# Order of VectorE's two tasks in the combines of a two-layer MoE decoder step

**Profiler page.** The page is one execution under the profiler, slowest core; times in us unless marked ns, Lnnn a source line. Parts: engine busy times, 40 slices in busy tenths (PEclk is TensorE's granted clock), DMA queues, the critical chain, the costliest instruction groups (busy, mean ns, idle before and its releaser), DMA issues.

```text
span 1923.4 us, 24287 instructions
## 1 busy us (share of the span) xinstructions
PE 1720.5 (89%) x9648; PEld 1255.8 (65%) x9648; DVE 779.0 (40%) x1690; ACT 372.5 (19%) x614; POOL 192.1 (10%) x294
## 2 busy tenths in 40 slices
PE   5999999997969997799979999999998997889983
PEld 2777777774748886677753654645636775778863
DVE  1234344445252110666665654555554114221104
ACT  3212222222031111311121121311311002111111
POOL 0000000000011222000003003021040000122110
PEclk9999899998979999899979998999999998899996
DMA  8444444444238998411117319155082122679923
GB/s 347 156 154 145 143 154 154 154 155 187 75 115 282 381 364 312 168 56 55 50 54 266 146 44 343 34 180 225 22 321 91 66 68 91 206 263 370 365 88 148
DMA packets 95843, 336.49 MB, mean 175 GB/s; under 512 B 15824, under 2 KB 15824, under 8 KB 94976
## 3 DMA queue, kind: packets, MB, share of 16 engines
q1 hardware_dynamic: 63648, 234.13, 34.2%
q0 software_dynamic: 32096, 100.96, 14.2%
HBM read 281.78 MB, written 70.03 MB: 183 GB/s over the span
## 4 chain that ended last, share of the span: by engine, by line
PE 78%; DVE 9%; DMA 6%; ACT 3%; issue 2%; POOL 1%; DVEq 0%; SPq 0%; POOLq 0%; ACTq 0%
PE ps L582 30%; PE ps L905 13%; PE ps L911 6%; PE ps L696 4%; PE ps L594 3%; PE ps L1205 2%; PE ps L1126 2%; PE ps L604 2%; PE ps L917 2%; DMA out_mc_s<-ring 2%; DMA ring<-in_c 2%; PE ps L1178 2%; PE ps L1161 1%; PE ps L1151 1%; DMA arena<-y_rows 1%
## 5 line engine op out<-in xcount | busy, mean ns | idle before, releaser
L582 PE MATMUL ps<-hT,ring 128*128 128x288 f32 x1792 | 464.5, 420 | 15.2 <-ACT hT L1277 9.9
L582 PEld LDWEIGHTS ps<-hT,ring 128*128 128x128 f32 x1792 | 350.7, 197 | 121.6 <-issue 13.8
L905 PEld LDWEIGHTS ps<-arena,ring 128*128 128x128 f32 x2048 | 240.1, 196 | 21.0 <-issue 14.4
L905 PE MATMUL ps<-arena,ring 128*128 128x128 f32 x2048 | 241.3, 280 | 6.6 <-DVE arena L1900 5.3
L582 PE MATMUL ps<-arena,ring 128*128 128x288 f32 x768 | 188.4, 409 | 3.4 <-DVE arena L2298 3.4
L582 PEld LDWEIGHTS ps<-arena,ring 128*128 128x128 f32 x768 | 146.8, 191 | 44.6 <-DVE arena L2298 3.9
L1907 DVE TENSOR_TENSOR arena<-ps,arena 128x128 f32<-128x128 f32 x64 | 18.6, 291 | 283.6 <-ACT arena L1396 283.6
L911 PE MATMUL ps<-ring,arena 128*128 128x512 f32 x256 | 114.8, 592 | 0.0
L911 PEld LDWEIGHTS ps<-ring,arena 128*128 128x128 f32 x256 | 46.3, 190 | 46.9 <-issue 46.9
L696 PE MATMUL ps<-ring,hT 128*128 128x128 f32 (+1 forms) x640 | 73.7, 275 | 1.0 <-DVE arena L1733 1.0
L696 PEld LDWEIGHTS ps<-ring,hT 128*128 128x128 f32 (+1 forms) x640 | 71.7, 181 | 2.9 <-DVE arena L1733 1.9
(11 more groups left out here) (420 smaller groups left out, 2166.5 us busy)
## 6 DMA issues: line engine op xcount, KB each, us to landing
ring<-in_wstream SPq DMA_DIRECT2D x376, 512.0 KB, 5.7
ring<-in_c SPq DMA_DIRECT2D x32, 512.0 KB, 6.7
arena<-in_c SPq DMA_DIRECT2D x32, 512.0 KB, 7.2
out_mc_s<-arena POOLq DMA_DIRECT2D x64, 256.0 KB, 5.8
out_mc_s<-ring POOLq DMA_DIRECT2D x64, 256.0 KB, 6.4
arena<-in_wstream POOLq DMA_DIRECT2D x24, 512.0 KB, 9.5
arena<-y_rows POOLq DMA_DIRECT2D x8, 1024.0 KB, 8.3
arena<-in_hg POOLq DMA_DIRECT2D x8, 512.0 KB, 4.1
```

What stands on the lines that cost most here:

```text
L582: mm = pe.matmul(ps[:, 2 * p + half, 0:TH], ring[:, r, c * P:(c + 1) * P], rhs(k)[:, TH * half:TH * (half + 1)], start=(k == 0), stop=(k = ...
L905: mm = pe.matmul(ps[:, n // 2, P * (n % 2):P * (n % 2 + 1)], w[:, P * c:P * (c + 1)], rows[:, c, :], start=(c == 0), stop=(c == DC - 1))
```

**Starting point.**

| what | value |
|---|---|
| median of 3 runs | 1926.96 us (1925.49 to 1933.54) |
| profiled execution, its own time | 1926.25 us |
| profiled execution, its span | 1923.4 us |
| TensorE busy | 1720.5 us, 89% of the span |
| VectorE busy | 779.0 us, 40% |
| ScalarE busy | 372.5 us, 19% |
| chain that ended last | TensorE 78%, VectorE 9%, DMA 6%, ScalarE 3% |

**Computes.**

```
out = jnp.einsum('nef,efd->nd', hid * combine[..., None].astype(hid.dtype), w2)
...
x = x + g2 * hier_moe(h, ...)
...
h = rmsnorm(x, p['norm_g'][l, 0]) * (1 + sc1) + sh1     # next layer
...
y = rmsnorm(x, p['final_g'])                            # after the last layer
```

**Modification.** In both combines (the function is called for each layer) VectorE adds the rows of a block only after it has finished the block before. Until now it added the rows of block j + 1 before it finished block j. The instructions and their waits are the same ones; only their order on VectorE differs.

```diff
-                rows_added(0)
                 for j in range(TJ):
-                    if j + 1 < TJ:
-                        rows_added(j + 1)
+                    rows_added(j)
                     dve.wait_ge(s["comb_full"].sem, TJ * layer + j + 1)
```

**Forecast.** VectorE was taken to set a combine's pace; exposed transposes (4.5 and 5.4 us) less 1.7 and 1.9 us, plus 1.4 us each, gave about 4.2 and 4.9 us, and about 1 us for the clock led to 1937 us, between 1932 and 1944.

**Effect.** The kernel needs nearly the same time, 0.39% more.

| what | before | after |
|---|---|---|
| median of 20 runs each | 1925.55 us (1917.07 to 1933.54) | 1932.86 us (1921.61 to 1944.64) |
| ratio | | 1.0039, 95% interval 1.002 to 1.0057 |
| span of the profiled execution | 1923.4 us | 1930.6 us |

The kernel is slower by 0.39%, about 7.5 us; the interval stands for 3.9 to 11 us, and the two medians lie 7.3 us apart. The page after: busy times of all engines, nearly those of before, and each engine's share of the chain that ended last.

What follows compares the result with a forecast made beforehand.

Steps and rivals of the forecast that it cites:

- Transposes exposed: Before finishing blocks 1 to 3, VectorE idles during transposes: 4.5 us added in the first combine, 5.4 us in the second.
- What comes back: Shorter VectorE waits and block 0 finished some 0.4 us earlier return 1.7 us in the first combine, 1.9 us in the second.
- The late last block: At each combine's end, block 4's addition and transposes are no longer hidden: 6.3 us instead of 4.9, 1.4 us more.
- The clock: TensorE at half clock for one block's transposes in the first combine, two in the second, 0.9 us more per block.
- The 1 us added for a clock that rises later: Allowance of about 1 us on top of both combines' sums, for TensorE being idler and its clock rising later.
- The strongest case against a loss beyond 0.5%: TensorE at full clock from the second transposes on in both combines: 3.3 and 3.1 us added, 1933.4 us; within 0.5%: 0.44.
- That nothing later fills the gap: No prefetch fills VectorE's idle time, since the stage after a combine waits for the norm of all blocks; no size given.
- The time: Whole kernel: 1937 us, between 1932 and 1944; chances 0.02 faster, 0.44 within 0.5%, 0.54 slower.

**Why the prediction was nearly right.**

The main cause: with the new order VectorE, which sets the pace of a combine, stands idle while TensorE transposes each block, because that block's addition now comes only after the block before it is finished; the old order ran the addition ahead and hid the transposes under the finishing. (A combine is the end of a layer: for each of five blocks of tokens VectorE adds two rows, TensorE transposes the sums, and VectorE multiplies by the gate and adds to the residual, which finishes the block. It is measured from its first addition to the logarithm behind its last sum of squares.) VectorE's waits inside the second combine grew from 3.5 to 7.3 us and the combine from 22.45 to 26.56 us; the first went from 22.06 to 27.79 us. With half of each block's transposes taken away (half of the summed rows left out of the result), both combines together fell by 5.47 us in the new order and by 0.69 us in the old one.

- Transposes exposed, put at 1.2 us a block at full clock and 0.9 us more at half clock: VectorE idled 1.19 us and 2.06 us in front of a block. Right.
- What comes back, 1.7 and 1.9 us: the additions no longer wait for their rows from DRAM (1.28 us in front of block 3 in the first combine), the 1.53 us for which VectorE waited in front of block 2 in the second combine no longer come on top (the wait there is now 1.19 us), and block 0's finishing began 3.29 us instead of 3.69 us after the first addition, the 0.4 us that was forecast. Right.
- The late last block, 1.4 us in each combine: with only its addition moved early again, the second combine fell by 1.46 us, from 26.56 to 25.10 us. Right. In the first combine the same move gave 2.69 us, but there the clock differed too.
- The clock: one half-clock block was expected in the first combine and two in the second. This step failed. In the first the clock was half for block 1 and rose only during block 2's transposes (waits of 2.06 and 1.45 us), and fell again ahead of the last sums (about 1 us); in the second only block 1 had half clock. So the first combine cost 5.73 us instead of 4.2, the second 4.11 instead of 4.9. The 1 us added for a clock that rises later made up for it by chance, 9.84 us in all against 10.1 us: the clock rose later in the first combine alone (about 13 us behind the first addition instead of 5 us; about 11 us before and after in the second), and the fall ahead of the last sums was not forecast.
- The strongest case against a loss beyond 0.5% was full clock from the second transposes on, with 3.3 and 3.1 us added. With TensorE kept busy by transposes that nothing reads, so that it had that clock, the combines took 25.67 and 25.68 us, 3.61 and 3.23 us more than before: close. The half clock, 2.12 and 0.88 us, is a smaller part than the idling.
- That nothing later fills the gap: the stretch between the combines was 4.9 us shorter after the change, but that is not the change's doing. With the new order in the first combine alone it took 1086.5 us, with the old order there 1083.0 us and, unchanged, 1088.1 us; over all eight traces it lay between 1083.0 and 1088.1 us with the old order in the first combine, and between 1083.2 and 1091.3 us with the new one. With only the first combine changed the kernel took 1929.94 us, ratio 1.0034 (1.001 to 1.0057); with only the second, ratio 1.0021 (1.0001 to 1.0042).
- The time: 1937 us was forecast, 1932.86 us measured, and the greater chance (0.54) was put on a loss beyond 0.5%, while it was 0.39% (0.2% to 0.57%). Of the 4.1 us between them, 1.4 us lie in the start: the forecast added to 1926.96 us, the median of three runs, and the median of 20 was 1925.55 us. The profiled combines lost 9.84 us while the medians differ by 7.3 us, and both are within the interval of 3.9 to 11 us. Part of the difference is that the first combine does not pay for the clock in each execution: the same instructions took 26.55 us there in another run, which would make 8.6 us in all. Whether the rest is chance stays open.

**What to carry to other kernels.**

Where an engine feeds another and takes the result back (here VectorE adds, TensorE transposes, VectorE finishes), the feeding of the next block belongs ahead of the finishing of this one, if the finishing is long enough to cover the work in between (here 2.15 us for 1.04 us). The price of the other order is the length of the work in between plus a handover for each block (1.19 us for 1.09 us of transposes), and the last block loses more, as its addition and its transposes both come into the open (1.46 us). When such a change moves the whole time by less than executions scatter, read the stage from its own start to its own end, where two executions agree to 0.1 us as long as the clock does.

**What the runs showed of the hardware.**

- The granted clock is a part of a stage's time that identical instructions do not fix. The first combine in the new order took 27.79 us in one profile and 26.55 us in another; in the first the granted clock fell to 0.50 ahead of the last sums, behind a stretch in which TensorE had been busy 0.59 of 2.00 us; in the other TensorE had been busy 0.57 of 2.00 us in the same place, and the clock stayed at 1.00 (2.4 GHz; 0.50 is 1.2 GHz). The Trainium skill, "TensorE: Matmul & The Clock Gate", Part 1: The HAM clock gate, says that the throttled state is the default, that activity releases it, and that the point at which the clock changes differs from run to run. On the last point these two traces agree: VectorE waited 1.45 us for the transposes of block 2 in the one and 1.19 us in the other.
- More work on an idle engine can shorten a stage: 38 transposes that nothing reads, put into TensorE's gaps, took the combines to 25.67 and 25.68 us, 2.12 and 0.88 us less. The granted clock was 1.00 from the transposes of block 1 on, where without them it was still 0.50. In the first combine 1.24 of the 2.12 us also came back in an execution without them (26.55 us), and the whole kernel took 1940.52 us in its one run.
- A row addition took 1.22 us wherever it stood, and two back to back 2.35 us. The Trainium skill, "VectorE: DVE Perf Modes", The TRN2 errata, gives (N + 151) / 0.96 ns for a float32 addition of N elements in a partition, which makes an estimate of 1.22 us for N = 1024; the trace agrees.
